# Reordering splits and one inversion in a two-block transformer kernel

**Profiler page.** The page is one execution under the profiler, slowest core; times in us unless marked ns, Lnnn a source line. Parts: engine busy times, 40 slices in busy tenths (PEclk is TensorE's granted clock), DMA queues, the critical chain, the costliest instruction groups (busy, mean ns, idle before and its releaser), DMA issues.

```text
span 1305.6 us, 23369 instructions
## 1 busy us (share of the span) xinstructions
PE 1245.3 (95%) x8696; PEld 1129.4 (87%) x8696; DVE 812.6 (62%) x1139; ACT 598.1 (46%) x976; POOL 454.3 (35%) x252
## 2 busy tenths in 40 slices
PE   6999998999989999999999999988999997999998
PEld 6999998877878999999998888867447896999998
DVE  6778875947855577777454934575324584655555
ACT  5444446526643454444445443344104534655553
POOL 0344336633443524433436541131000373122221
PEclk9999998899999899999979999999999998999999
DMA  8677763343325467776314433223112253455553
GB/s 316 231 266 268 281 216 120 107 130 130 114 82 161 166 203 267 274 279 228 129 49 129 129 104 107 81 67 112 64 65 97 69 175 129 162 180 187 179 179 111
DMA packets 58092, 206.98 MB, mean 159 GB/s; under 512 B 6576, under 2 KB 8240, under 8 KB 57776
## 3 DMA queue, kind: packets, MB, share of 16 engines
q1 hardware_dynamic: 49824, 177.23, 40.9%
q0 software_dynamic: 6912, 25.17, 5.5%
q10 hardware_dynamic: 1296, 3.74, 0.9%
HBM read 205.07 MB, written 1.05 MB: 158 GB/s over the span
## 4 chain that ended last, share of the span: by engine, by line
PE 83%; DVE 9%; ACT 4%; issue 2%; DMA 1%; POOL 1%; DVEq 0%; ACTq 0%; SPq 0%; POOLq 0%
PE psum L589 20%; PE psum L590 19%; PE psum L591 19%; PE psum L560 8%; PE psum L1200 2%; PE psum L925 2%; PE psum L719 1%; PE psum L1065 1%; PE psum L610 1%; POOL own_parts L2703 1%; PE psum L1103 1%; DVE low L2498 1%; PE psum L1222 1%; PE psum L873 1%; DMA high<-pos 1%
## 5 line engine op out<-in xcount | busy, mean ns | idle before, releaser
L589 PE MATMUL psum<-parts 128*128 128x256 f32 x1584 | 452.3, 286 | 17.1 <-DVE parts L1998 9.4
L590 PE MATMUL psum<-parts 128*128 128x256 f32 x1584 | 451.0, 285 | 0.0
L591 PE MATMUL psum<-parts 128*128 128x256 f32 x1584 | 450.8, 285 | 0.0
L589 PEld LDWEIGHTS psum<-parts 128*128 128x128 f32 x1584 | 307.2, 194 | 17.9 <-issue 15.4
L590 PEld LDWEIGHTS psum<-parts 128*128 128x128 f32 x1584 | 307.2, 194 | 0.0
L591 PEld LDWEIGHTS psum<-parts 128*128 128x128 f32 x1584 | 307.0, 194 | 0.0
L2711 POOL TENSOR_TENSOR parts<-low,parts 128x1024 fp32r<-128x1024 f32 x60 | 159.6, 2659 | 361.9 <-ACT parts L1395 361.9
L1395 ACT ACTIVATE parts<-low 128x1024 fp32r<-128x1024 f32 x198 | 207.0, 1054 | 161.5 <-DMA low<-stream 161.0
L2703 POOL TENSOR_TENSOR own_parts<-low,parts 128x1024 fp32r<-128x1024 f32 x76 | 186.9, 2471 | 201.9 <-ACT parts L1464 201.9
L1998 DVE TENSOR_TENSOR parts<-low,parts 128x1024 fp32r<-128x1024 f32 x138 | 167.3, 1224 | 45.7 <-ACT parts L1395 42.0
L560 PE MATMUL psum<-low 128*128 128x256 f32 (+1 forms) x512 | 131.1, 410 | 1.2 <-ACT high L1477 1.2
(11 more groups left out here) (347 smaller groups left out, 1941.0 us busy)
## 6 DMA issues: line engine op xcount, KB each, us to landing
low<-stream SPq DMA_DIRECT2D x334, 512.0 KB, 3.5
high<-conditioning POOLq DMA_DIRECT2D x48, 512.0 KB, 4.9
high<-wuq ACTq DMA_DIRECT2D x1, 1152.0 KB, 11.8
low<-x SPq DMA_DIRECT2D x4, 256.0 KB, 5.7
high<-ctx ACTq DMA_DIRECT2D x1, 1024.0 KB, 5.8
out<-low SPq DMA_DIRECT2D x8, 128.0 KB, 1.8
low<-cst ACTq DMA_DIRECT2D x1, 850.5 KB, 6.3
low<-vec ACTq DMA_DIRECT2D x1, 157.5 KB, 5.7
```

The lines of the kernel that those rows point to most:

```text
L589: pe.matmul(out, w_hi[:, cols_], x_hi, start=start, stop=False, **kw)
L590: pe.matmul(out, w_hi[:, cols_], x_lo, start=False, stop=False, **kw)
L591: return pe.matmul(out, w_lo[:, cols_], x_hi, start=False, stop=stop, **kw)
```

**Timings so far.**

| what | before |
|---|---|
| time, median of 3 runs | 1321.67 us (1307.25 to 1334.83) |
| profiled execution, its time and its span | 1307.25 us, 1305.6 us |
| TensorE busy | 1245.3 us, 95% of the span |
| VectorE, ScalarE, GpSimd busy | 62%, 46%, 35% |
| upper copy in the feed-forwards (ScalarE, L1395) | 198 of 1054 ns in the mean |
| lower subtraction there (VectorE, L1998) | 138 of 1224 ns in the mean |
| lower subtraction on GpSimd (L2711) | 60 of 2659 ns in the mean |
| split matmul (L589 to L591) | 285 ns in the mean, pipelined |
| share of the chain of waits that is TensorE | 83% |

**Computes.**

```python
def swiglu(x, w_gate, w_up, w_down):
    return (jax.nn.silu(x @ w_gate) * (x @ w_up)) @ w_down
...
    proj = u @ w_in
    cq, ckv, kr, dq, dk, dv, g = jnp.split(proj, np.cumsum(IN_SPLITS)[:-1].tolist(), axis=-1)
    q = (rms_norm(cq, q_norm_g) @ w_uq).reshape(B, S, MLA_HEADS, MLA_NOPE + MLA_ROPE)
    ...
    o_a = dense_attention(q, k_a, v_a).reshape(B, S, MLA_WIDTH)
    ...
    o_b = dilated_mixture(qd, kd, vd).reshape(B, S, DIL_WIDTH)
    gates = jax.nn.sigmoid((g + b_gate).reshape(B, S, N_BRANCH, D_MODEL))
    merged = gates[:, :, 0] * (o_a @ w_branch_a) + gates[:, :, 1] * (o_b @ w_branch_b)
    return merged @ w_out
...
def conv_ffn(h, w_up, conv_w, w_down):
    a, g = jnp.split(dwconv(h @ w_up, conv_w), 2, axis=-1)
    return (jax.nn.silu(g) * a) @ w_down
```

**Patch.** Four things move, with no operation added or taken out. In the feed-forwards ScalarE's upper copy and VectorE's lower subtraction of one weight tile go ahead of the split of the hidden chunk (in the first two chunks only for the second one). The upper copies of the first two gate tiles go from among the query and key heads to behind the copies of the values. The places of the gate tiles' upper parts, and of the first two output tiles, are exchanged. VectorE's inversion for q_norm goes behind the next two operations on the rotation angles.

```diff
--- before.py
+++ after.py
@@ -236,8 +236,8 @@
 
 
 SPLIT_TILES, SPLIT_PLACE = [], {}
-for tiles, places in ((tiles_between(("cq", 0), ("dv", 3)), range(6)), (tiles_between(("g1", 0), ("g1", 15)), (5, 4)),
-                      (tiles_between(("out1", 0), ("out1", 7)), (5, 4, 0, 1, 2, 3)),
+for tiles, places in ((tiles_between(("cq", 0), ("dv", 3)), range(6)), (tiles_between(("g1", 0), ("g1", 15)), (4, 5)),
+                      (tiles_between(("out1", 0), ("out1", 7)), (4, 5, 0, 1, 2, 3)),
                       (tiles_between(("rows", 0), ("sz", 3)), range(6)),
                       (tiles_between(("wm", 0), ("wat", 3)), range(12, 18)),
                       (tiles_between(("out2", 0), ("out2", 7)), (12, 13, 0, 1, 2, 3, 4, 5))):
@@ -1405,17 +1405,20 @@
 
                 def turn(i, par):
                     gate(par, i * 2 + (2 + par), True, i)
+                    upper(k, 12 + 3 * par, i)
                     upper_hidden(par, i * 2 + (FC * k + 2 + par))
-                    upper(k, 12 + 3 * par, i)
                     upper(k, 13 + 3 * par, i)
                     upper(k, 14 + 3 * par, i)
 
                 for par in range(2):
                     gate(par, par, k > 0, 0)
-                    upper_hidden(par, FC * k + par)
-                    if k == 1 and par == 0:
-                        upper(1, 5)
+                    if par == 0:
+                        upper_hidden(par, FC * k + par)
+                        if k == 1:
+                            upper(1, 5)
                     upper(k, 6 + 3 * par)
+                    if par == 1:
+                        upper_hidden(par, FC * k + par)
                     upper(k, 7 + 3 * par)
                     upper(k, 8 + 3 * par)
                 with act.Fori(0, DC) as i:
@@ -1592,16 +1595,16 @@
                     act.activation(dst[0:64, 2 * n + a, :], bank(name)[64 * a:64 * a + 64, 0:T], ACT.Copy)\
                        .then_inc(read_done(name) if a else S(sem), 1)
 
-            weight_upper(AT[("g1", 0)])
             for n in range(4):
                 two_heads(f"uq{n}", q, n, "q_even")
             copy_bank("uqr", q_rope, bank("uqr"))
-            weight_upper(AT[("g1", 1)])
             for n in range(4):
                 two_heads(f"uk{n}", kh, n, "k_even")
             act.wait_ge(S("tiles_used"), AT[("uv", 0)] + 1)
             for n in range(2):
                 act.activation(va[:, n, :], psum[:, 2 + n, :], ACT.Copy).then_inc(S("va_copied"), 1)
+            weight_upper(AT[("g1", 0)])
+            weight_upper(AT[("g1", 1)])
             act.dma_start(ctx_raw, dram["ctx"]).then_inc(S("ctx_loaded"), 16)
 
             def exps(k):
@@ -2031,16 +2034,19 @@
 
                 for par in range(2):
                     product(par, par, 0)
-                    lower_hidden(par, FC * k + par)
-                    if k == 1 and par == 0:
-                        lower(1, 5)
+                    if par == 0:
+                        lower_hidden(par, FC * k + par)
+                        if k == 1:
+                            lower(1, 5)
                     lower(k, 6 + 3 * par)
+                    if par == 1:
+                        lower_hidden(par, FC * k + par)
                     lower(k, 7 + 3 * par)
                 def turn(i, beside):
                     for par in range(2):
                         product(par, i * 2 + (2 + par), i)
+                        lower(k, 12 + 3 * par, i)
                         lower_hidden(par, i * 2 + (FC * k + 2 + par))
-                        lower(k, 12 + 3 * par, i)
                         lower(k, 13 + 3 * par, i)
                         beside(i, par)
 
@@ -2159,10 +2165,10 @@
                     link(dve.tensor_scalar(ang[:, n, s, :], posf, c("freq", 2)[:, n:n + 1], None, ALU.mult))
                 if n == 0:
                     invert("mix_pre")
-            invert("q_norm")
             turns = tab.rearrange("p (n s) t -> p n s t", n=2)
             link(dve.tensor_scalar(turns, ang, 1.0 / TWO_PI, None, ALU.mult))
             link(dve.tensor_scalar(turns[:, :, 1, :], turns[:, :, 1, :], 0.25, None, ALU.add))
+            invert("q_norm")
             link(dve.tensor_scalar(turns, turns, MAGIC, None, ALU.add))
             link(dve.tensor_scalar(turns, turns, -MAGIC, None, ALU.add))
             for i, part in enumerate(two_pi_parts()):
```

**Predicted.** The prediction took TensorE, busy for 95% of the span, to bound the kernel. Its terms summed to 6.3 us more (3.6 + 2.3 - 0.4 + 0.8), yet it expected 1320 us, range 1306 to 1338 us.

**Outcome.** The edit cost 1.1% of the run time.

The changed kernel takes 1331.45 us in the median of 20 runs (1324.45 to 1339.20). The ratio to the kernel before is 1.0107, with a 95% interval of 1.0080 to 1.0134: slower by one per cent. The ratio leaves out runs that lie over 1.5% above the fastest run of their kernel, ten of the 20 before and none of the 20 after, so the medians of all 20 runs lie closer, at 1327.78 us (1307.25 to 1343.00) before and 1331.45 us after.

What follows compares the result with a forecast made beforehand.

Steps and rivals of the forecast that it cites:

- The sum and the forecast: Whole kernel: terms 3.6 + 2.3 - 0.4 + 0.8 gave 6.3 us more, half a per cent; forecast 1320 us.
- The inversion for q_norm: First mixer: behind two VectorE operations of 2.69 and 2.52 us, it makes TensorE wait about 3.6 us.
- The gate copies: First mixer: first gate tile's parts ready at about 307.6 us, a TensorE wait of 3.5 us, counted as 2.3 us.
- at the query heads: First mixer: ScalarE empties the query heads' banks 1 us earlier, a gain of about 0.4 us.
- The exchange of places: Places of the gate tiles' upper parts and first two output tiles: exchanging them costs nothing.
- The feed-forwards: Three feed-forwards: hidden part later by one copy and one subtraction; disappears in the loop, 0.8 us for three starts.
- The way to the other side: Feed-forwards: sparing TensorE 0.2 us in each of 66 chunks would win 13 us, less 6, ending near 1314 us.

**Why the prediction was wrong.**

The main cause of the loss lies in the first mixer. Two moves there, the inversion for q_norm put behind two VectorE operations and the copies of the first two gate tiles put behind those of the values, made TensorE wait where it had not waited, and in most traces its clock then ran at half for some microseconds: the mixer took 227.08 and 227.44 us in two traces of the kernel before, and 235.09 and 235.05 us in two of the changed kernel, about 8 us more. Of these, 5.4 to 5.7 us are idle time of TensorE and 2.3 to 2.5 us longer busy time. With the feed-forward order alone, and the two moves left out, the mixer took 227.90 us and the kernel 1321.12 us (ratio 0.9971, 0.9928 to 1.0014) against 1331.45 us for the whole change. With only the inversion put back the kernel took 1328.69 us, with only the gate copies put back 1327.38 us, both between the two, but within the noise of the 1331.79 us that the whole change took beside them.

- **The sum and the forecast did not agree: this step failed.** The terms gave 6.3 us more, and yet the forecast of 1320 us lay 1.7 us under the 1321.67 us of the kernel before: a small gain was forecast where the prediction's own terms gave a loss. What it set against the terms was that the runs of the kernel before lie 27.6 us apart. The runs showed the loss: the ratio is 1.0107, with an interval of 0.54 per cent that stands clear of 1. The terms had the right sign but were too small: for the mixer they gave 5.5 us where it lost 8.0 us, as they held no price for the clock. The range of 1306 to 1338 us did hold the 1331.45 us, and the time did stay within 2%.
- **The inversion for q_norm: right in its wait, but priced too low.** The prediction said that it would stand behind two VectorE operations and that TensorE would wait 3.6 us. The wait was 3.76 us, and 3.50 us in a second trace. What was left out is the clock: behind the wait of 3.76 us TensorE was granted 0.57 of its clock for 4 us, though behind that of 3.50 us it had all of it. With this move alone the mixer took 235.12 us, 8.0 us more, 3.8 us of it idle and 4.3 us longer busy time (7.2 us more with the new feed-forward order beside it, by 234.65 less 227.44 us).
- **The gate copies: right in their wait, but priced too low in the same way.** The prediction had a wait of 3.5 us, of which it took off 1.2 us for an old wait close behind and 0.4 us at the query heads, 1.9 us net. The wait was 3.57 us, the old one of 1.36 us was gone, and half clock followed. With the gate copies moved and the inversion in its old place, the mixer took 230.68 us, 3.6 us more than before: 2.0 us of idle time, as counted, and 1.6 us of longer busy time, which was not. The exchange of places moved together with these copies in each run, so its own price is not shown.
- **The feed-forwards: mis-sized in the traces.** The prediction said that the later hidden part "disappears" in the loop and costs 0.8 us at the three starts. At the start of the first feed-forward alone TensorE had a new wait of 2.75 to 3.19 us in four of the five traces with the new order. In the loop, the trace after the change shows where the step fails, on ScalarE, VectorE and TensorE:

```profile
173.54 1.06 ACT L1395 ACTIVATE parts<-low 128x1024 fp32r<-128x1024 f32 x1 [2.58 <-DMA low<-stream]
174.50 0.40 ACT L1401 ACTIVATE parts<-low 128x256 fp32r<-128x256 f32 x1
...
175.77 0.42 DVE L2007 TENSOR_TENSOR parts<-low,parts 128x256 fp32r<-128x256 f32 x1
...
176.24 0.39 PE L589 MATMUL psum<-parts 128*128 128x256 f32 x1 [0.87 <-DVE parts L2007]
```

  A weight tile landed late, ScalarE waited 2.58 us for it with the hidden chunk behind it in its queue, and TensorE waited 0.87 us for the hidden part. One more upper copy and one more subtraction were counted; that the hidden chunk would also inherit the wait for a load was not. How much this costs differs from run to run: the first feed-forward took 216.65 to 225.19 us in the five traces with the new order, against 213.33 and 213.69 us in the two traces of the kernel before. But those two traces are of the lowest times of 20 and of ten executions, and the old order has a stalled pattern of its own: 229.11 us in the kernel with the inversion alone and 239.04 us in the one with the gate copies alone. In the times the new order is no worse than the old one, so this step cost the forecast little.
- **The way to the other side**, that the new order would spare TensorE time in each chunk, did not come true by the ratio: for the kernel with that order alone it is 0.9971, with an interval that holds 1. By the medians of all executions on that chip it is 11.3 us quicker (1321.12 us against 1332.45 us), near the 13 us named, but hardly in the way named: in the loops of its trace TensorE waits for late hidden parts too (0.5 to 1.3 us, three times in the first feed-forward), while its times spread over 13.0 us and those of the kernel before over 30.0 us. The stalled pattern that the old order can fall into would fit this; it is not shown, as no execution of the kernel before over 1309.60 us was traced.

What stays open: the idle time adds up from the two moves (3.8 and 2.0 us alone, 5.7 us together), but the longer busy time does not (4.3 and 1.6 us alone, 2.3 us together), since the stretches at half clock do not stay in place; and the part of the loss beyond the mixer, about 2 us by the times (1331.45 less 1321.12 us from runs on different chips, less 8 us), was not traced to a cause. By the medians of all executions the loss is smaller or none: 1327.78 us before and 1331.45 us after (20 each), and on another chip 1332.76 us (19) and 1331.79 us (4). That would fit a feed-forward order that gives back what the mixer costs, and was not tested further.

**What to carry to other kernels.**

An operation that an engine does not wait for is not in that engine's way: before moving it back, look who waits for its result, and count the operations it will stand behind at the length they have in that place, not at their length alone. Where the bounding engine gets a new wait of some microseconds, add the stretch at half clock that can follow it to the price; here TensorE's busy time grew by 4.3 us beside one new wait of 3.7 us, and by 1.6 us beside another of 3.6 us. Putting a copy that depends on a load ahead of one that does not makes the second inherit every late load, even if the order looks free when all loads are on time. And before a trace is taken as the measure, see where its execution lies among the others: the 1307.25 us traced here is the lowest of 20, in a kernel with a median of 1327.78 us.

**What the runs showed of the hardware.**

A one-input operation of VectorE ran several times slower beside GpSimd's subtractions: one on 128x1024 took 2.77 us while GpSimd worked through five of them, and 0.67 us just after they had ended. The Trainium skill, "SBUF — State Buffer", section "Who interferes with whom", states that "only the shared port pair causes contention, and it's an exclusive lock", and counts this kind of operation among those that can take the pair; the rows agree with that. The inversion's wait would then come from there: by the 0.67 us, two such operations begun at 235.62 us would have ended at about 237.0 us (an estimate, not tried), before TensorE came to the spread at 237.32 us in the kernel before.

The old feed-forward order can fall into a pattern that repeats. The timeline of VectorE and GpSimd in the kernel with the inversion alone, in the first feed-forward:

```profile
149.21 2.71 POOL L2711 TENSOR_TENSOR parts<-low,parts 128x1024 fp32r<-128x1024 f32 x1 [3.38 <-ACT parts L1395]
149.54 5.86 DVE L2029 SCALAR_TENSOR_TENSOR high<-high,low 128x1024 f32<-128x1024 f32 x3
```

GpSimd's subtraction began 0.33 us ahead of three accumulations of VectorE, which then took 5.86 us; in the first trace of the kernel before, three such accumulations took 3.67 us, with GpSimd's subtraction beginning 2.92 us after them (106.30 and 109.22 us). The 2.2 us of difference make the gate scaling behind them late: VectorE goes on to it at 155.31 us without a pause, and TensorE, idle for 1.92 us, gets the hidden part at 157.59 us. That the order of start is what keeps the pattern going was argued from these rows and not tested.
